# The opening of the first layer reordered: modulation products, first statistics, scan powers

### Which function is being tuned?

```python
def trunk(x, c, h0_re, h0_im, p, keep_v):
    for l in range(DEPTH):
        mod = (jax.nn.silu(c) @ p['w_ada'][l] + p['b_ada'][l])[:, None, :]
        sh1, sc1, gt1, sh2, sc2, gt2 = jnp.split(mod, 6, axis=-1)
        h = rmsnorm(x, p['g_norm1'][l]) * (1.0 + sc1) + sh1
        proj = h @ p['w_in'][l]
        pu, pv, ps, pga, pgb = jnp.split(proj, ..., axis=-1)
        u = jax.nn.gelu(pu)
        v = rmsnorm(jax.nn.gelu(pv), p['g_v'][l])
        mixed = causal_chunk_mix(v, p['w_spatial'][l], p['b_spatial'][l])
        y_b, h_last = s5_branch(ps, ...)
        merged = jax.nn.sigmoid(pga) * (u * mixed) + jax.nn.sigmoid(pgb) * y_b
        x = x + gt1 * (merged @ p['w_out'][l])
        h = rmsnorm(x, p['g_norm2'][l]) * (1.0 + sc2) + sh2
        x = x + gt2 * (jnp.square(jax.nn.relu(h @ p['w_ff1'][l])) @ p['w_ff2'][l])
    return rmsnorm(x, p['g_final']), ...

def s5_branch(xs, lam_re, lam_im, log_dt, b_re, b_im, c_re, c_im, d_skip, w_glu, b_glu, h0):
    a_bar = jnp.exp(lam * dt)
    b_bar = ((a_bar - 1.0) / lam)[:, :, None] * b_mat
    bu = jnp.einsum('blgh,gph->blgp', xf, b_bar)        # plus a_bar * h0 at position 0
    _, hs = lax.associative_scan(_ssm_combine, (a_full, bu), axis=1)
    y = jnp.einsum('blgp,ghp->blgh', hs, c_mat).real + d_skip * xf
    ...
```

### What does the change do?

TensorE makes three modulation products before the statistics of tile 0 and the fourth behind them. The queue that loads x asks for tile 0 only when the first modulation block has landed; two constants that were loaded there come later under a semaphore of their own. The eight squarings leave the first layer's coefficients and are done in three groups behind the evacuations of S of tiles 1, 2 and 3, with temporaries outside the arena; the gather of the coefficients waits for the copies of the coefficients and no longer for the powers. The state table's first step no longer waits for an expansion.

```diff
--- before.py
+++ after.py
@@ -249,6 +249,7 @@
     dve_done = sig("dve_done")
     pool_done = sig("pool_done")
     const_ld = sig("const_ld")
+    late_const = sig("late_const")
     cs_ld = sig("cs_ld")
     car_ld = sig("car_ld")
     cast_ld = sig("cast_ld")
@@ -403,9 +404,10 @@
 
         def first_norm_and_s():
             N = ("n1", 0)
+            for b in range(3):
+                ada(0, b)
             stat(N, 0)
-            for b in range(4):
-                ada(0, b)
+            ada(0, 3)
             slots = [weights(("S", 0, 0))]
             for ti in UP:
 
@@ -818,13 +820,15 @@
             h.tensor_scalar(out=out, in0=in0, scalar1=s1, scalar2=None, op0=op).then_inc(dve_done.sem, dve_done.one(key))
 
         def square(rr, ii):
-            last()
-            tt(sml(18)[:, 0:32], rr, rr, ALU.mult)
-            tt(sml(19)[:, 0:32], ii, ii, ALU.mult)
-            tt(sml(20)[:, 0:32], rr, ii, ALU.mult)
-            last()
-            tt(rr, sml(18)[:, 0:32], sml(19)[:, 0:32], ALU.subtract)
-            ts(ii, sml(20)[:, 0:32], 2.0, ALU.mult)
+
+            t = [sml(18 + i)[:, 0:32] for i in range(3)] if l else [smp[:].rearrange("p k n -> p (k n)")[:, 32 * i:32 * i + 32] for i in range(3)]
+            last()
+            tt(t[0], rr, rr, ALU.mult)
+            tt(t[1], ii, ii, ALU.mult)
+            tt(t[2], rr, ii, ALU.mult)
+            last()
+            tt(rr, t[0], t[1], ALU.subtract)
+            ts(ii, t[2], 2.0, ALU.mult)
 
         def cmul(o_re, o_im, s_re, s_im, f_re, f_im, t1, t2, key):
 
@@ -893,22 +897,28 @@
                 h.tensor_copy(out=s5c[:, i, :], in_=sml(12 + i)[:, 0:32]).then_inc(dve_done.sem, dve_done.one())
             h.tensor_copy(out=A8R, in_=a_r[:, 0:32]).then_inc(dve_done.sem, dve_done.one())
             h.tensor_copy(out=A8I, in_=a_i[:, 0:32]).then_inc(dve_done.sem, dve_done.one())
-            for _ in range(3):
-                square(A8R, A8I)
-            yield
-            last()
-            h.tensor_copy(out=ABR, in_=A8R).then_inc(dve_done.sem, dve_done.one())
-            h.tensor_copy(out=ABI, in_=A8I).then_inc(dve_done.sem, dve_done.one())
-            for i in range(5):
-                square(ABR, ABI)
-                if i == 1:
+            dve_done.now["copied", l] = dve_done.n
+
+        def powers():
+
+            for i in range(8):
+                if i == 3:
+                    last()
+                    h.tensor_copy(out=ABR, in_=A8R).then_inc(dve_done.sem, dve_done.one())
+                    h.tensor_copy(out=ABI, in_=A8I).then_inc(dve_done.sem, dve_done.one())
+                square(*((A8R, A8I) if i < 3 else (ABR, ABI)))
+                if l == 0 or i in (2, 4):
                     yield
             dve_done.now["powers", l] = dve_done.n
 
         for part, hf in parts:
             if part == "a":
                 yield from coefficients()
+                if l:
+                    yield from powers()
                 yield
+            elif part == "p":
+                yield from powers()
             elif part == "s":
                 if l and hf:
                     yield
@@ -928,7 +938,8 @@
                 yield
                 for tau in range(1, 9):
                     (sr, si), (o_r, o_i) = ((v[2], v[3]), (v[0], v[1])) if tau % 2 else ((v[0], v[1]), (v[2], v[3]))
-                    e.wait_ge(act_done, act_done.at(("wc", l, hf, tau - 2)))
+                    if tau > 1:
+                        e.wait_ge(act_done, act_done.at(("wc", l, hf, tau - 2)))
                     last()
                     cmul(o_r, o_i, sr, si, f[0], f[1], v[4], v[7], ("wc", l, hf, tau))
                     yield
@@ -1473,6 +1484,7 @@
             last()
             done(h.tensor_scalar(out=vrs[:], in0=vrs[:], scalar1=1.0 / 1024.0, scalar2=EPS, op0=ALU.mult, op1=ALU.add), ("vm", l))
             e.wait_ge(act_done, act_done.at(("vr", l)))
+            e.wait_ge(late_const, late_const.at("all"))
             done(h.reciprocal(out=vrs[:], in_=vrs[:]), ("vrec", l))
             last()
             for hh in range(4):
@@ -1594,7 +1606,7 @@
         done(h.memset(epsb[:], EPS), "ones")
         N = ("n1", 0)
         advance(gen_dve(e, h, 0, [("a", 0)]), 20)
-        for_states, for_features = gen_dve(e, h, 0, [("s", 1)]), gen_dve(e, h, 0, [("c", 1)])
+        for_states, for_features, for_scan = (gen_dve(e, h, 0, [p]) for p in (("s", 1), ("c", 1), ("p", 1)))
         advance(for_states, 4)
         advance(for_features, 2)
         e.wait_ge(const_ld, const_ld.at("all"))
@@ -1610,12 +1622,15 @@
         advance(for_features, 2)
         norm(N, UP, 2)
         s_evac(1)
+        advance(for_scan, 3)
         advance(for_states, 2)
         norm(N, UP, 3)
         s_evac(2)
+        advance(for_scan, 3)
         advance(for_states, 1)
         norm(N, UP, 4)
         s_evac(3)
+        advance(for_scan, 3)
         advance(for_states, 3)
         s_evac(4)
         for l in range(DEPTH):
@@ -1713,7 +1728,7 @@
             v = lambda t: t.rearrange("p (g r t) -> p g r t", g=32, r=2)
             bc = lambda f: f.unsqueeze(2).unsqueeze(3).to_broadcast([128, 32, 2, 16])
             e.wait_ge(h0_ld, h0_ld.at(l))
-            e.wait_ge(dve_done, dve_done.at(("powers", l)))
+            e.wait_ge(dve_done, dve_done.at(("copied", l)))
 
             e.wait_ge(mm_done, mm_done.at(("Q", l, 0, 0)))
             tt(v(hT13), v(h0f), bc(AR), ALU.mult)
@@ -1751,11 +1766,12 @@
             return t3[:, :, t0:t0 + tn]
 
         h.dma_start(out=c_sb, in_=cT.rearrange("(k p) n -> p k n", p=128)).then_inc(cs_ld.sem, cs_ld.dma("cs"))
+        for o, i in ((vec_sb[:], vecs.rearrange("l p n -> p l n")), (msk[:], msk_d)):
+            h.dma_start(out=o, in_=i).then_inc(const_ld.sem, const_ld.dma("all"))
+        e.wait_ge(w_ld[0], w_ld[0].at(("ada", 0, 0)))
         h.dma_start(out=xt(0), in_=cols(xT3, 0)).then_inc(x_ld[0].sem, x_ld[0].dma("first"))
-        for o, i in ((vec_sb[:], vecs.rearrange("l p n -> p l n")), (msk[:], msk_d), (ident[:], ident_d), (gfin_sb[:], gfin)):
-            h.dma_start(out=o, in_=i).then_inc(const_ld.sem, const_ld.dma("all"))
         e.wait_ge(ac_st, ac_st.at(0))
-        e.wait_ge(dve_done, dve_done.at(("powers", 0)))
+        e.wait_ge(dve_done, dve_done.at(("copied", 0)))
         for g in range(8):
             src = ac_d[0:1, 8 * g:8 * g + 8, :, :].rearrange("o k i n -> o (k i n)")
             h.dma_start(out=arena[16 * g:16 * g + 16, :], in_=src.to_broadcast([16, 2048])).then_inc(car_ld.sem, car_ld.dma(0))
@@ -1764,6 +1780,8 @@
         h.dma_start(out=xt(1), in_=cols(xT3, 1)).then_inc(x_ld[1].sem, x_ld[1].dma("first"))
         e.wait_ge(w_ld[2], w_ld[2].at(("S", 0, 1)))
         h.dma_start(out=xt(2), in_=cols(xT3, 2)).then_inc(x_ld[2].sem, x_ld[2].dma("first"))
+        for o, i in ((ident[:], ident_d), (gfin_sb[:], gfin)):
+            h.dma_start(out=o, in_=i).then_inc(late_const.sem, late_const.dma("all"))
         e.wait_ge(x_ld[2], x_ld[2].at("first"))
         h.dma_start(out=xt(3), in_=cols(xT3, 3)).then_inc(x_ld[3].sem, x_ld[3].dma("first"))
```

### Where does the old version spend its time?

How to read it: one execution, slowest core, us unless ns; L and a number is a source line. 1 busy time by engine, 2 the same in 40 slices (tenths; PEclk the granted TensorE clock), 3 DMA queues, 4 the chain that set the end, 5 groups by cost and what they waited for, 6 DMA issues and landing times.

```text
span 2056.2 us, 38117 instructions; the slowest of 8 cores (2044.1 to 2056.2 us)
## 1 busy us (share of the span) xinstructions
PE 1931.8 (94%) x13512; PEld 1064.9 (52%) x13512; DVE 1233.3 (60%) x2676; ACT 920.0 (45%) x1847; POOL 156.2 (8%) x203
## 2 busy tenths in 40 slices
PE   1687999999999999999999999998999999999996
PEld 0244445554555555555555545554555555555553
DVE  6876788962664475576462688884366324343447
ACT  3865743454466334334066574455437530302123
POOL 1001101001000011011000100100000000000000
PEclk9888999999999999999999999999999999999998
DMA  9744444317541566676446321201763132222104
GB/s 189 156 109 91 62 64 58 62 55 148 91 112 23 84 110 118 122 134 115 71 145 162 55 43 22 42 27 59 152 128 76 23 60 42 42 42 42 28 15 165
DMA packets 156458, 171.85 MB, mean 84 GB/s; under 512 B 7728, under 2 KB 151216, under 8 KB 156144
## 3 DMA queue, kind: packets, MB, share of 16 engines
q0 software_dynamic: 91728, 99.40, 31.2%
q1 hardware_dynamic: 33184, 51.76, 7.9%
q10 hardware_dynamic: 31360, 18.26, 3.4%
HBM read 225.32 MB, written 32.96 MB: 126 GB/s over the span
## 4 chain that ended last, share of the span: by engine, by line
PE 80%; DVE 8%; DMA 4%; issue 4%; ACT 2%; ACTq 0%; DVEq 0%; POOL 0%; POOLq 0%; SPq 0%
PE ps L346 57%; PE ps L347 8%; PE ps L494 6%; DVE sb_arena L1262 4%; PE ps L560 3%; PE ps L582 2%; PE ps L473 2%; DMA sb_wts<-w_in 2%; DMA sb_wts<-w_ada 1%; PE ps L368 1%; DVE sb_bB L1262 1%; DMA sb_x<-xT 1%; PE ps L357 1%; DVE sb_bB L1492 1%; DMA sb_arena<-Bic 1%
## 5 line engine op out<-in xcount | busy, mean ns | idle before, releaser
L346 PE MATMUL ps<-sb_hb,sb_wts 128*128 128x416 bf16 (+3 forms) x4480 | 902.8, 342 | 28.7 <-DVE sb_bA L1350 13.4
L346 PEld LDWEIGHTS ps<-sb_hb,sb_wts 128*128 128x128 bf16 x4480 | 431.9, 99 | 380.9 <-issue 48.5
L1324 DVE SCALAR_TENSOR_TENSOR sb_x<-ps,sb_mod,sb_x 128x416 f32<-128x416 f32 (+1 forms) x400 | 248.1, 641 | 163.8 <-PE ps L347 163.3
L346 PE MATMUL ps<-sb_bB,sb_wts 128*128 128x416 bf16 (+1 forms) x1680 | 332.3, 338 | 1.9 <-DVE sb_x L1324 1.9
L346 PE MATMUL ps<-sb_bA,sb_wts 128*128 128x416 bf16 (+1 forms) x1680 | 332.3, 338 | 1.3 <-ACT sb_bA L1148 1.3
L1034 ACT ACTIVATE sb_tb<-ps 128x416 bf16<-128x416 f32 (+1 forms) x320 | 157.5, 514 | 341.4 <-PE ps L347 317.3
L346 PEld LDWEIGHTS ps<-sb_bB,sb_wts 128*128 128x128 bf16 x1680 | 164.2, 98 | 130.6 <-issue 2.3
L346 PEld LDWEIGHTS ps<-sb_bA,sb_wts 128*128 128x128 bf16 x1680 | 163.8, 98 | 129.1 <-issue 1.5
L347 PE MATMUL ps<-sb_hb,sb_wts 128*128 128x416 bf16 (+3 forms) x640 | 218.1, 341 | 0.0
L999 ACT ACTIVATE sb_hb<-sb_x 128x416 bf16<-128x416 f32 (+1 forms) x200 | 96.1, 536 | 173.5 <-DVE sb_x L1324 153.9
L1262 DVE TENSOR_TENSOR sb_arena<-sb_arena,sb_s5c 128x1024 f32<-128x1024 f32 (+2 forms) x152 | 150.2, 997 | 14.7 <-DVE sb_arena L1262 0.5
(11 more groups left out here) (156 smaller groups left out, 1769.4 us busy)
## 6 DMA issues: line engine op xcount, KB each, us to landing
sb_wts<-w_ff POOLq DMA_DIRECT2D x64, 512.0 KB, 8.9
sb_wts<-w_ada POOLq DMA_DIRECT2D x48, 512.0 KB, 9.8
sb_wts<-w_in POOLq DMA_DIRECT2D x40, 512.0 KB, 10.2
sb_x<-xT SPq DMA_DIRECT2D x8, 1664.0 KB, 17.6
sb_wts<-tctab POOLq DMA_DIRECT2D x16, 640.0 KB, 4.3
xs<-sb_x SPq DMA_DIRECT2D x4, 1664.0 KB, 6.1
sb_x<-xs SPq DMA_DIRECT2D x4, 1664.0 KB, 20.3
yT<-sb_x SPq DMA_DIRECT2D x4, 1664.0 KB, 6.4
```

What stands on the lines that cost most here:

```text
L346: h.matmul(bank[:, 0:tn], lhsT=wts[:, s, k, 128 * mm:128 * mm + 128], rhs=bufk(src, k, t0, tn), start=(k == 0), stop=False)
L1324: done(h.scalar_tensor_tensor(out=x[:, m, 0:hc], in0=p[:, 0:hc], scalar=mod[:, gate + m, 0:1], in1=x[:, m, 0:hc], op0=ALU.mult, op1=ALU.ad ...
```

### How long did it take before?

| what | value |
|---|---|
| time, median of 3 runs | 2059.9 us (2059.32 to 2145.15) |
| span of the profiled execution, slowest core | 2056.2 us (cores 2044.1 to 2056.2) |
| busy in the span | PE 94%, DVE 60%, ACT 45%, POOL 8% |
| chain that ended last | PE 80%, DVE 8%, DMA 4%, issue 4%, ACT 2% |
| first state product (L473) on TensorE | 159.26 us |
| VectorE busy between 66 and 78 us, and between 78 and 87 us | 8.95 and 6.45 us (idle together 5.6 us) |
| three squarings to the next copy, start to start (VectorE) | 20.46 to 23.12 us |

### Faster or slower?

The edit cost 0.83% of the run time.

| | before | after |
|---|---|---|
| median | 2059.9 us | 2078.83 us |
| ratio after / before, 95% interval | | 1.0083 [1.0069, 1.0097] |
| profiled execution, span of the slowest core | 2056.2 us (core 4) | 2074.4 us (core 3) |

The ratio makes the change 17.1 us slower (14.2 to 20.0). In some executions the cores of one die run at a lower granted clock; the ratios leave those out, and a median of all runs can lie above them.

A forecast was written before the change was run, and what follows sets the result against it. Bound in the first 160 us by saturated transfers, then VectorE and ScalarE alternately. 15 us late, partly absorbed to about 10, with about 2 us for powers: 2059.9 + 11 = 2071 us, range 2060 to 2079 us.

The forecast's parts named there:

- Bottleneck: transfers first, then VectorE and ScalarE in turn: First 160 us, up to TensorE's state products: transfers saturated first (share 1.22 between 30 and 45 us), later VectorE and ScalarE alternate.
- Third block's weights at about 42 us: Third modulation product: same bytes ahead in another order, so its weights land at about 42 instead of 44.18 us.
- The forecast's own rival: Modulation weights about 10 us earlier without x's first tile, shift absorbed, S request chain 3 us earlier: 2057 us; no separate chance.
- 5.6 us of the delay absorbed by VectorE's idle time: Between 66 and 87 us VectorE's 5.6 us of idle time goes, absorbing part of the 15 us delay; about 10 remain.
- Powers: two groups into ScalarE's waits, the third about 2 us: VectorE: first group fits a 3.04 us wait for ScalarE, second probably the same wait a tile later, last costs about 2 us.
- Time freed at 20 us doesn't reach the end: VectorE at 20 us: moved powers free about 7.4 us, the dropped wait another 2.8 us; neither should reach the end.
- The sum: First normalisation 15 us late, about 10 us remaining, last powers about 2 us: state products and end about 11 us later.

### Why the direction was right and two sizes were not

The main cause: ScalarE runs its program in order, and in that order the first two expansions of the state table stand behind the root of the first tile's statistics. The change put those statistics behind the third modulation product, whose weights land at about 45 us, and let x's first tile land at about 39 instead of 21 us. Either is enough to keep the expansions, and VectorE behind them, waiting. With nothing altered in the changed kernel but ScalarE's order, the two expansions ahead of the squares and the root, the time went from 2078.83 to 2061.47 us, against 2058.61 us for the kernel before (ratio 1.0007 [0.9985, 1.0029]). The requests and TensorE's order were left as they were in that run, and the landings stayed within about 1.3 us, so to within the interval they cost only through ScalarE's order.

That ScalarE and VectorE keep their order is also what the Trainium skill says (Perfetto Trace Analysis, section "Tensor Engine Instruction (MATMUL, LD_WEIGHTS)"): ScalarE, VectorE and GpSimd execute strictly first in, first out. The trace of the changed kernel agrees: VectorE had finished the first state step at 25.36 us (its last row starts at 24.67 and takes 0.69), and its expansion started at 51.97 us, just behind the root.

Point by point:

- *Bottleneck: transfers first, then VectorE and ScalarE in turn.* Borne out: the first tile's squares waited 23.04 us for x, and the third modulation product 14.87 us for its weights. The forecast that the statistics would hold up the root, the root the expansions, and these VectorE's second state step, is what the trace shows (27.77 us of idle time in VectorE, ended by ScalarE's expansion).
- *Third block's weights at about 42 us.* This step missed. It was guessed that a new order of the transfers would bring them 2 us forward. They landed no earlier: the product that waits for them started at 44.7 us (median of eight cores; 43.6 before), at 45.65 us on the slowest core. VectorE then resumed at 57.13 us (median of eight cores 56.2), not near 54 us, and the first normalisation started 17.6 us late (median of eight cores), not 15. The forecast's own rival was that without x beside them the weights would come 10 us earlier. That held in part for the first two blocks, which came 6 and 5 us earlier than with x asked for at once, and not for the third, which decides.
- *5.6 us of the delay absorbed by VectorE's idle time.* This step missed by more. The 5.6 us of idle time, between 66 and 87 us, were read on the slowest core, which had the most of it; on the other seven the same stretch holds 0.9 to 4.6 us. On that core the way from the first tile's normalisation to the third's did shrink by 5.1 us, from 42.4 to 37.3 us. But in the medians of the eight cores it took 39.0 us before (52.0 to 91.0) and 37.3 us after (69.6 to 106.9), so that only 1.7 us were absorbed; after the change it is 37.0 to 37.6 us on every core.
- *Powers: two groups into ScalarE's waits, the third about 2 us.* Borne out in the changed kernel's trace: the wait at the first group fell from 3.04 to 0.37 us, at the second from 2.93 us to nothing, and the third stood between 158.21 and 159.98 us, 1.8 us of VectorE with nothing to hide it. With the powers moved and the two other parts undone the kernel took 2058.2 us (ratio 1.0002 [0.9976, 1.0028]), so the part as a whole can't be told from no change.
- *Time freed at 20 us doesn't reach the end.* Borne out. With the powers alone, VectorE gave it back in waits of 6.18 us for ScalarE and 4.83 us for the gather of the coefficients.
- *The sum.* Forecast 15 us late, 5.6 us absorbed, about 2 us for the powers, in all about 11 us; read from the traces 17.6 - 1.7 + 1.9 = 17.8 us at the evacuation of the last tile, where the last term is the rest of the difference. The first state product on TensorE, forecast about 11 us later, came 17.8 us later too (155.7 to 173.5 us, medians), and the end moved as much, as forecast: 17.1 us (14.2 to 20.0). The result, 2078.83 us, lay at the very top of the range, which ended at 2079; that it still lay inside is owed to the width of the range, as both missed sizes were too favourable.

The two parts, TensorE's order and x's late request, don't add, because they hold the same root. TensorE's order alone took 2072.64 and 2073.03 us (about 14 over 2058.61), x's late request alone 2070.14 us (ratio 1.0046, 9.5 us), both and the powers 17.1 us (ratio 1.0083). In those three the root ended at 50.6, 47.5 and 52.1 us on the slowest core: the later of two late inputs decides. That x's request can cost by itself was not in the forecast, which spoke only of TensorE's order.

One thing stays open: the kernel with ScalarE's order altered starts its V products 3 us after the kernel before (184.3 against 181.3 us, medians), while its time is 1.4 us over it with an interval from -3.1 to 6.0 us. Whether these microseconds are real was not settled.

### What carries over to other kernels?

Before an operation is moved behind an input that lands later, follow what waits for it into the other engines' programs: there the cost is everything that stands behind the waiting instruction, related to it or not. When both inputs of a chain are late, fix the order of the engine that waits, not one of the inputs. Slack is to be read on all cores before it is counted on: here the slowest core had the most of it.

### What did the runs show of the hardware?

Taking x's 1.66 MB out of the first 20 us brought the first two weight blocks forward and not the third. Their products started at 18.9, 27.0 and 44.7 us (medians of eight cores), against 24.8, 32.3 and 43.9 us in the kernel that has TensorE's order alone and asks for x at once. In the first 20 us the transfers also moved fewer bytes. The windows, slowest core of each, first the kernel before, then the changed one (last columns: granted clock, transfer share, GB/s):

```profile
0.00:20.00 20.00, 0.00 (x0) 0.00 (x0) 7.13 (x35) 5.09 (x7) 5.34 (x11) 1.00 0.91 210
```

```profile
0.00:20.00 20.00, 0.00 (x0) 0.00 (x0) 6.00 (x27) 5.09 (x7) 5.33 (x11) 1.00 0.88 162
```

The two other kernels that asked for x at once moved 197 and 207 GB/s in this stretch, the two others that asked late 168 and 171, at shares of 0.87 to 0.94 in all of them. From request to landing x's first tile took 18.9 us when asked for at 1.54 us and 19.7 us when asked for at 19.98 us (slowest cores; medians of eight 19.9 and 20.0). So the same tile took about as long either way, beside the weights and the S5 matrices in the one case and beside the weights and the gather of the coefficients in the other.

The Trainium skill (DMA: Bandwidth & Descriptors, section "Rules for kernel authors") says that transfers issued from different engines run on the same 16 transfer engines and interleave. The trace agrees: x's tile is asked for by SyncE and the weights by GpSimd, and with x's tile beside it the first block's product started 5.9 us later (24.8 against 18.9 us). Why the first 20 us moved fewer bytes at nearly the same busy share was not tested.
